# Products of an expert's tile regrouped: sixteen with the weights' high parts, then eight with their low parts

## The chip, the cores and the metric

The kernel runs on one NeuronCore of one Trainium2 chip. The metric is device time in microseconds (us); the kernel before takes 4102.62 us, the median of three runs (4099.51 to 4103.07). The engines are named as in the profile: PE is TensorE (PEld its weight loads), DVE VectorE, ACT ScalarE, POOL GpSimd, SP SyncE.

## The reference

A decoder layer on 2048 tokens of width 1024: modulation, a mixer of GLA and retention heads, and then a mixture of 32 experts of which each token uses 4. The change touches the experts alone:

```python
logits = (hf @ w_router + b_router).astype(jnp.float32)
top_val, top_idx = lax.top_k(logits, TOP_K)              # 4 of 32
weights = jax.nn.softmax(top_val, axis=-1)
gu = lax.ragged_dot(xs, w_gu, group_sizes) + b_gu[sorted_e]       # 1024 -> 2048
gate, up = jnp.split(gu, 2, axis=-1)
gate = jnp.minimum(gate, 7.0); up = jnp.clip(up, -7.0, 7.0)
act = (up + 1.0) * (gate * jax.nn.sigmoid(1.702 * gate))
out = lax.ragged_dot(act, w_down, group_sizes) + b_down[sorted_e] # 1024 -> 1024
```

## The kernel before

**Split products.** A float32 product is made of three on the PE: operand and weight are each split in a high part (a cast to the PE's format, on ACT) and a low part (what is left, subtracted on DVE), and high x high, high x low and low x high are summed in PSUM (`split_product`, lines 116, 117 and 118). The activations are the stationary operand (128x128), the weights move (128x512).

**Groups, tiles, chunks, pieces.** The experts' work is a list of 35 groups; a group is one expert with T = 1 to 4 tiles of 128 token rows. There are 79 tiles. Each group runs six chunks of 512 weight columns: 0 to 3 of `w_gu` (gate, up, gate, up), 4 and 5 of `w_down`. In a chunk each tile takes 8 steps `s` of 3 products, so 24 products on one PSUM bank. A chunk's weights come in four pieces of two steps (512 KB each): SP loads them into a ring of 8 buffers (`load`), ACT casts a piece to `whi` (`weights_hi`, line 1860, signals `hi_done`), DVE subtracts to `wlo` (`weights_lo`, line 1953, signals `lo_done`, which also frees the ring's buffer). `whi` and `wlo` are double: chunk c uses buffer c % 2 (`weights_first` and `weights_split` in the profile). A piece may be cast when the PE has done with the same piece two chunks before, in all tiles; the PE says so with `mm_piece[j]` after the last product of piece j of each tile.

**The PE's program** walks groups, chunks, tiles and steps in an order written out by hand. In the first tile of a chunk it waits for each piece in turn (`lo_done`). Between products it also makes transposes and waits for what they need: the next tile's rows in chunk 0 at `s == 1` (`own_rows`, line 2074, eight transposes); in chunk 2 at `s == 7` the transposes of the first half of the activations (`activations(G, 0, t)`, line 2082, four transposes, waiting for `act_done`, line 1993 on DVE); in chunk 3, tile 1, at `s == 7` those of the second half's tile 0 (`activations(G, 1, 0)`); in chunk 4 at the start of every later tile (`activations(G, 1, t)`). In chunk 4, tile 0, at `s == 4` stand the transposes of the next group's first rows (`next_row`), and, in a group of one tile, `activations(G, 1, 0)` before them. From `s == 4` on chunk 4 reads the activations' second half: the PE waits there for their low part (`alo_done`, line 2010 on DVE, which follows the cast at line 1882 on ACT).

**The other engines' order.** DVE makes in chunk c's turn the four low pieces of chunk c+1 and then reads chunk c's banks (line 1976 for a gate, lines 1987, 1991 and 1993 for an up). After chunk 3 it makes the low part of tile 0's second half (line 2010), two low pieces of chunk 5, the low part of the next rows (line 1959), two more pieces, and then per tile the weighing (line 2022) and line 2010. ACT casts pieces and, at fixed places between them, makes the sigmoid gates (line 1887: after the second piece of chunk 2, and after the second of chunk 4) and the casts of activations (line 1882) and rows (line 1865).

## Time and profile before

| | |
|---|---|
| time, median of three runs | 4102.62 us |
| time, lowest and highest | 4099.51 and 4103.07 us |
| span of the profiled execution | 4097.7 us |
| mean granted clock of the PE, share of full | 0.978 |
| busy: PE, PE weight loads | 3893.5 us (95%), 3198.7 us (78%) |
| busy: DVE, ACT, POOL | 2347.9 us (57%), 1531.9 us (37%), 570.1 us (14%) |

The profiled execution has a span from its first to its last instruction; no time of its own is recorded beside it, and the median of the three runs is 4.9 us above that span. Busy time of the PE counts from the start of a product to its modelled end, and products overlap, so a row's duration (0.39 us) is longer than the distance to the next product's start. The experts' stage lies between 1226.9 and 4032.2 us.

### The profile page before, as it was taken

The page shows a single profiled execution, that of the slowest core. Times are in us where ns is not written, and L with a number is a line of the kernel's source. Part 1 is how long each engine was busy: PE and PEld are TensorE (multiplying, and loading weights), DVE is VectorE, ACT ScalarE, POOL GpSimd, SP SyncE. Part 2 cuts the span into 40 slices and gives each one's busy share as a digit, 9 for nine tenths or more (in the row PEclk, how much of TensorE's full clock was granted, in tenths as well). Part 3 has the DMA queues.
Part 4 walks back from the last instruction along what each step waited for, and adds up shares of the span by engine and source line. Part 5 has one row for each costly group of instructions (what it writes and reads, how often), then busy time and mean ns, then how long its engine had stood idle before and what let it go on. Part 6 is the DMA issues. An engine that isn't in the chain of part 4 may idle for free. (4 is left out here: it accounts for less than half of the span.)

```text
span 4097.7 us, 64304 instructions
## 1 busy us (share of the span) xinstructions
PE 3893.5 (95%) x18356; PEld 3198.7 (78%) x18357; DVE 2347.9 (57%) x3725; ACT 1531.9 (37%) x2258; POOL 570.1 (14%) x600
## 2 busy tenths in 40 slices
PE   7999999898979999999999999999999999999993
PEld 4888788787867878878877788878888788888782
DVE  5263342796775664564675666586555656544752
ACT  3232321572223442333453444364343434322532
POOL 1110110111220111111110201111110211111102
PEclk9999999899989999999999999999999999999997
DMA  6442441764345784565685777597575857544836
GB/s 236 162 134 87 151 144 61 244 213 154 128 148 181 237 285 116 153 233 138 196 280 174 221 243 226 153 344 224 167 233 169 257 170 228 152 135 114 265 102 189
DMA packets 347524, 763.09 MB, mean 186 GB/s; under 512 B 29849, under 2 KB 29906, under 8 KB 342818
## 3 DMA queue, kind: packets, MB, share of 16 engines
q1 hardware_dynamic: 289138, 600.04, 42.8%
q0 software_dynamic: 55120, 151.68, 15.1%
q10 hardware_dynamic: 3200, 10.53, 0.6%
q8 instruction: 37, 0.61, 0.1%
q14 instruction: 29, 0.24, 0.0%
HBM read 653.81 MB, written 108.33 MB: 186 GB/s over the span
## 5 line engine op out<-in xcount | busy, mean ns | idle before, releaser
L1860 ACT CAST weights_split<-weights_raw 128x1024 fp32r<-128x1024 f32 x420 | 432.0, 1055 | 493.9 <-PE tok_bank_acc L118 448.6
L116 PE MATMUL tok_bank_acc<-weights_first,weights_split 128*128 128x512 f32 x1264 | 505.9, 400 | 10.7 <-DVE weights_first L1953 8.4
L1953 DVE TENSOR_TENSOR weights_split<-weights_raw,weights_split 128x1024 fp32r<-128x1024 f32 x420 | 490.5, 1219 | 24.0 <-ACT weights_split L1860 15.7
L116 PE MATMUL tok_bank_acc<-weights_split 128*128 128x512 f32 x1264 | 494.8, 391 | 3.1 <-DVE weights_split L1953 2.8
L1953 DVE TENSOR_TENSOR weights_first<-weights_raw,weights_first 128x1024 fp32r<-128x1024 f32 x416 | 483.7, 1219 | 22.6 <-ACT weights_first L1860 20.2
L1838 POOL DMA_INDIRECT y_rows<-tok_act_row,tok_token x123 | 202.9, 1649 | 2107.9 <-DVE tok_act_row L2022 2058.6
L118 PE MATMUL tok_bank_acc<-weights_first,weights_split 128*128 128x512 f32 x1264 | 494.0, 391 | 0.0
L117 PE MATMUL tok_bank_acc<-weights_first,weights_split 128*128 128x512 f32 x1264 | 493.6, 390 | 0.0
L118 PE MATMUL tok_bank_acc<-weights_split 128*128 128x512 f32 x1264 | 492.1, 389 | 0.0
L117 PE MATMUL tok_bank_acc<-weights_split 128*128 128x512 f32 x1264 | 492.0, 389 | 0.0
L1860 ACT CAST weights_first<-weights_raw 128x1024 fp32r<-128x1024 f32 x416 | 425.5, 1050 | 170.6 <-PE tok_bank_acc L118 122.9
L116 PE MATMUL pro_bank_acc<-pro_w_hi,pro_h_hi 128*128 128x512 f32 x896 | 356.2, 398 | 2.2 <-DVE pro_h_lo L590 2.0
L118 PE MATMUL pro_bank_acc<-pro_w_hi,pro_h_lo 128*128 128x512 f32 x896 | 350.9, 392 | 0.0
L117 PE MATMUL pro_bank_acc<-pro_w_lo,pro_h_hi 128*128 128x512 f32 x896 | 350.8, 392 | 0.0
L2022 DVE SCALAR_TENSOR_TENSOR tok_act_row<-tok_bank_acc,tok_share,tok_g 128x512 f32<-128x512 f32 x123 | 92.1, 749 | 362.4 <-PE tok_bank_acc L118 362.4
L116 PEld LDWEIGHTS tok_bank_acc<-weights_first,weights_split 128*128 128x128 f32 x1264 | 238.0, 188 | 61.4 <-issue 10.9
L116 PEld LDWEIGHTS tok_bank_acc<-weights_split 128*128 128x128 f32 x1264 | 237.3, 188 | 53.6 <-issue 2.5
L118 PEld LDWEIGHTS tok_bank_acc<-weights_first,weights_split 128*128 128x128 f32 x1264 | 237.9, 188 | 50.8
L1987 DVE SCALAR_TENSOR_TENSOR tok_gate_up<-tok_bank_acc,tok_bias 128x512 f32<-128x512 f32 x158 | 108.9, 689 | 292.9 <-PE tok_bank_acc L118 292.9
L118 PEld LDWEIGHTS tok_bank_acc<-weights_split 128*128 128x128 f32 x1264 | 237.3, 188 | 49.8
L117 PEld LDWEIGHTS tok_bank_acc<-weights_split 128*128 128x128 f32 x1264 | 237.4, 188 | 48.3
L1882 ACT CAST tok_a_hi<-tok_bank_ta 128x512 fp32r<-128x512 f32 x158 | 92.6, 586 | 486.8 <-PE tok_bank_ta L2082 486.8
(327 smaller groups left out, 6739.5 us busy)
## 6 DMA issues: line engine op xcount, KB each, us to landing
weights_raw<-in_w_gu SPq DMA_DIRECT2D x560, 512.0 KB
weights_raw<-in_w_down SPq DMA_DIRECT2D x280, 512.0 KB
tok_bias<-in_b_gu SPq DMA_DIRECT2D x35, 1024.0 KB
early_w_raw<-in_w_in POOLq DMA_DIRECT2D x14, 2048.0 KB, 11.1
proj<-pro_stage SPq DMA_DIRECT2D x112, 256.0 KB, 2.0
pro_w_ada<-in_w_ada POOLq DMA_DIRECT2D x64, 256.0 KB, 3.5
mix_late<-proj SPq DMA_DIRECT2D x48, 256.0 KB, 3.7
mod_w_ada<-in_w_ada SPq DMA_DIRECT2D x8, 1024.0 KB, 14.9
```

What stands on the lines that cost most here:

```text
L116: nc.tensor.matmul(out, act_hi, w_hi, start=first, stop=False)
L117: nc.tensor.matmul(out, act_hi, w_lo, start=False, stop=False)
L118: return nc.tensor.matmul(out, act_lo, w_hi, start=False, stop=last)
L1838: pool.indirect_dma_start(out=keep["y"][c - NGU], out_offset=bass.IndirectOffsetOnAxis(ap=token[:, t:t + 1], axis=0), in_=weighted_at(c, t ...
L1860: nc.scalar.copy(whi[c % 2][:, j * SK:(j + 1) * SK], raw[:, n % RAW]).then_inc(hi_done, 1)
L1882: nc.scalar.copy(ahi[:, t, 4 * q:4 * q + 4], ta[:]).then_inc(ahi_done, 1)
L1953: nc.vector.tensor_tensor(wlo[c % 2][:, rows], raw[:, n % RAW], whi[c % 2][:, rows], ALU.subtract).then_inc(lo_done, 1)
L1987: nc.vector.scalar_tensor_tensor(out=gu[:, u], in0=acc[:, bank(c, t)], scalar=1.0, in1=bias[:, column(c):column(c) + N], op0=ALU.add, op1= ...
L2022: nc.vector.scalar_tensor_tensor(out=weighted_at(c, t), in0=acc[:, bank(c, t)], scalar=share[:, t:t + 1], in1=g2[:, cols], op0=ALU.mult, o ...
```

## The change

A tile's 24 products in a chunk are regrouped. The first loop over `s` makes high x high and low x high (16 products), waiting only for the high pieces (`hi_done`); the second loop makes high x low (8 products) and waits there for the low pieces. `mm_piece[j]` is signalled in the second loop. What stood at a value of `s` between the products (transposes and waits) stays at that value of `s` in the first loop. Chunk 1's tile 0 gets a wait for its PSUM bank.

```diff
+        def highs(self, n):
+
+            return self.g * (PIECES * NCH) + n
...
                 for c in range(NCH):
-                    pe.wait_ge(lo_done, G.pieces(PIECES * c + 1))
+                    pe.wait_ge(hi_done, G.highs(PIECES * c + 1))
                     for t in range(GT):
                         with pe.If(G.T > t):
...
                             if t > 0:
                                 pe.wait_ge(read_done, G.chunk_tile(c - 1, t) if c else G.chunks_before(0))
+                            elif c == 1:
+                                pe.wait_ge(read_done, G.chunks_before(0))
                             elif c >= 2:
                                 pe.wait_ge(read_done, G.chunk_tile(c - 2, 0))
                             a_hi, a_lo = (xhi, xlo) if c < NGU else (ahi, alo)
                             for s in range(KD):
-                                if s and s % SK == 0:
-                                    mm.then_inc(mm_piece[s // SK - 1], 1)
-                                    if t == 0:
-                                        pe.wait_ge(lo_done, G.pieces(PIECES * c + s // SK + 1))
+                                if s and s % SK == 0 and t == 0:
+                                    pe.wait_ge(hi_done, G.highs(PIECES * c + s // SK + 1))
                                 if c == 2 and s == KD - 1:
                                     activations(G, 0, t)
...
-                                mm = split_product(nc, acc[:, bank(c, t)], a_hi[:, t, s], a_lo[:, t, s],
-                                                   whi[c % 2][:, s], wlo[c % 2][:, s], s == 0, s == KD - 1)
+                                for a in (a_hi, a_lo):
+                                    nc.tensor.matmul(acc[:, bank(c, t)], a[:, t, s], whi[c % 2][:, s],
+                                                     start=(s == 0 and a is a_hi), stop=False)
+                            for s in range(KD):
+                                if s % SK == 0 and t == 0:
+                                    pe.wait_ge(lo_done, G.pieces(PIECES * c + s // SK + 1))
+                                mm = nc.tensor.matmul(acc[:, bank(c, t)], a_hi[:, t, s], wlo[c % 2][:, s], start=False,
+                                                      stop=(s == KD - 1))
+                                if s % SK == SK - 1 and s < KD - 1:
+                                    mm.then_inc(mm_piece[s // SK], 1)
                             mm.then_inc(mm_done, 1)
```

## Rows read from the trace of the kernel before

**Rows 1.** The page: span, and busy time by engine.

```profile
span 4097.7 us, 64304 instructions
PE 3893.5 (95%) x18356; PEld 3198.7 (78%) x18357; DVE 2347.9 (57%) x3725; ACT 1531.9 (37%) x2258; POOL 570.1 (14%) x600
```

**Rows 2.** Experts' stretch: us; busy PE, PEld, DVE, ACT, POOL; PEclk, DMA share, GB/s.

```profile
1226.90:4032.20 2805.30, 2752.83 (x12632) 2261.89 (x12632) 1652.69 (x1940) 1102.40 (x1308) 388.04 (x341) 1.00 0.64 198
```

**Rows 3.** Groups of instructions: count | busy us, mean ns | idle us before, its releasers.

```profile
L116 PE MATMUL tok_bank_acc<-weights_split 128*128 128x512 f32 x1264 | 494.8, 391 | 3.1 <-DVE weights_split L1953 2.8 <-issue 0.3
...
L1953 DVE TENSOR_TENSOR weights_split<-weights_raw,weights_split 128x1024 fp32r<-128x1024 f32 x420 | 490.5, 1219 | 24.0 <-ACT weights_split L1860 15.7 <-issue 4.3
...
L1860 ACT CAST weights_split<-weights_raw 128x1024 fp32r<-128x1024 f32 x420 | 432.0, 1055 | 493.9 <-PE tok_bank_acc L118 448.6 <-DMA weights_raw<-in_w_gu 39.1 <-DMA weights_raw<-in_w_down 4.3
```

**Rows 4.** Who PE and PEld waited for: us in total, times, longest.

```profile
PE tok_bank_ta L2082 <- DVE tok_act_row L1993: 22.0, 18, 2.8
...
PE tok_bank_acc L116 <- DVE weights_first L1953: 13.5, 16, 1.4
...
PEld tok_bank_acc L116 <- DVE tok_a_lo L2010: 21.9, 34, 0.7
```

**Rows 5.** Timeline of PE, two-tile group, chunk 4: start us, us, instruction, idle before.

```profile
2389.32 0.40 PE L116 MATMUL tok_bank_acc<-weights_first,tok_a_hi 128*128 128x512 f32 x1
...
2392.08 1.03 PE L2074 MATMUL tok_bank_tx<-keep_const,tok_rows 128*128 128x128 f32 x8
...
2396.05 0.48 PE L116 MATMUL tok_bank_acc<-weights_first,tok_a_hi 128*128 128x512 f32 x1
...
2399.35 0.50 PE L116 MATMUL tok_bank_acc<-weights_first,tok_a_hi 128*128 128x512 f32 x1 [0.29 <-DVE tok_a_lo L2010]
```

**Rows 6.** Timeline of DVE in the same chunk.

```profile
2389.68 0.69 DVE L1987 SCALAR_TENSOR_TENSOR tok_gate_up<-tok_bank_acc,tok_bias 128x512 f32<-128x512 f32 x1 [3.47 <-PE tok_bank_acc L118]
...
2391.61 0.69 DVE L2010 TENSOR_TENSOR tok_a_lo<-tok_bank_ta,tok_a_hi 128x512 fp32r<-128x512 f32 x1
...
2398.61 0.68 DVE L2010 TENSOR_TENSOR tok_a_lo<-tok_bank_ta,tok_a_hi 128x512 fp32r<-128x512 f32 x1
```

**Rows 7.** Timeline of ACT, three-tile group, end of chunk 2.

```profile
1966.31 0.59 ACT L1882 CAST tok_a_hi<-tok_bank_ta 128x512 fp32r<-128x512 f32 x1 [5.32 <-PE tok_bank_ta L2082]
1966.79 2.00 ACT L1860 CAST weights_first<-weights_raw 128x1024 fp32r<-128x1024 f32 x2
```

**Rows 8.** Timeline of DVE, same group, chunk 3.

```profile
1975.87 0.69 DVE L1993 SCALAR_TENSOR_TENSOR tok_act_row<-tok_act_row,tok_gate_up 128x512 f32<-128x512 f32 x1
```

**Rows 9.** Timeline of PE, same group: chunk 3's first product, and tile 1's transposes.

```profile
1966.81 0.40 PE L116 MATMUL tok_bank_acc<-weights_split 128*128 128x512 f32 x1
...
1977.05 0.60 PE L2082 MATMUL tok_bank_ta<-keep_const,tok_act_row 128*128 128x128 f32 x4
```

**Rows 10.** Timeline of PE, four-tile group, chunk 3, tile 1.

```profile
3585.59 0.65 PE L2082 MATMUL tok_bank_ta<-keep_const,tok_act_row 128*128 128x128 f32 x4 [0.71 <-DVE tok_act_row L1993]
```

**Rows 11.** Timeline of PE, one-tile group: chunk 4, and the next group's first product.

```profile
2044.63 0.66 PE L2082 MATMUL tok_bank_ta<-keep_const,tok_act_row 128*128 128x128 f32 x4 [0.88 <-DVE tok_act_row L1993]
...
2046.69 0.50 PE L116 MATMUL tok_bank_acc<-weights_first,tok_a_hi 128*128 128x512 f32 x1 [0.44 <-DVE tok_a_lo L2010]
...
2055.82 0.49 PE L116 MATMUL tok_bank_acc<-weights_first,weights_split 128*128 128x512 f32 x1 [0.67 <-DVE weights_first L1953]
```

**Rows 12.** Timeline of DVE, same one-tile group: its start, chunks 3 and 4.

```profile
2018.81 0.75 DVE L2022 SCALAR_TENSOR_TENSOR tok_act_row<-tok_bank_acc,tok_share,tok_g 128x512 f32<-128x512 f32 x1 [4.57 <-PE tok_bank_acc L118]
2020.76 4.63 DVE L1953 TENSOR_TENSOR weights_split<-weights_raw,weights_split 128x1024 fp32r<-128x1024 f32 x4 [1.20 <-ACT weights_split L1860]
...
2042.70 0.68 DVE L1987 SCALAR_TENSOR_TENSOR tok_gate_up<-tok_bank_acc,tok_bias 128x512 f32<-128x512 f32 x1
```

**Rows 13.** Another one-tile group, chunk 4: PE's timeline.

```profile
2156.83 0.79 PE L116 MATMUL tok_bank_acc<-weights_first,tok_a_hi 128*128 128x512 f32 x1
```

**Rows 14.** Stretch around it, columns as in rows 2.

```profile
2155.80:2159.30 3.50, 3.46 (x12) 2.58 (x11) 3.22 (x4) 2.72 (x5) 0.00 (x0) 0.51 1.02 374
```

## The prediction

> **What bounds the kernel now.** I read the page first. PE is busy 95% of 4097.7 us and DVE 57% [rows 1], so PE sets the time; in the experts' 2805.3 us, from 1226.9 to 4032.2, it is busy 2752.8 us at full granted clock [rows 2]. Then the groups by line: x1264 for a pair of chunks is 16 products a tile, hence 79 tiles; x420 casts for the odd chunks is 12 pieces a group, hence 35 groups [rows 3]. Along PE's timeline the bursts of transposes tell the size of each group: 10 groups of one tile, 12 of two, 7 of three, 6 of four (10 + 24 + 21 + 24 = 79).
>
> The distance between products comes from two starts with 45 products between them: 1966.81 to 1977.05 is 10.24 us [rows 9], 0.2276 us each. A tile's 24 products take 5.46 us and the stage's 11,376 products 2589 us; the other 216 us are transposes and waits. Who PE waits for is next: the activations' line 1993 for 22.0 us, the low pieces (even chunks) for 13.5 us, and before PE's weight loads the activations' low part 34 times, 21.9 us [rows 4]. So what the change aims at, the wait for low pieces, is small. It arises in one-tile groups alone, where DVE has about as much to do per chunk (four pieces of 1.22 us [rows 3] and the bank's reading) as PE (5.46 us). In the other 25 groups PE never waits for a weight piece. What is left is to see which waits stand at a value of `s`, since the same `s` now comes after fewer products.
>
> **The change part by part.** The products are as many as before, with one weight load each before and after (PEld and PE have the same count [rows 1, 2]); I cost the new order of products at nothing. Inside a tile three points move against PE's work: `s == 7` comes after 14 products instead of 21 (7 x 0.2276 = 1.59 us earlier), `s == 4` after 8 instead of 12 (0.91 us earlier), `s == 1` after 2 instead of 3 (0.23 us). The work left behind each point grows by as much, so where the awaited thing comes at a fixed time, the tile ends that much later.
>
> (1) Chunk 4, `s == 4`, groups of two or more tiles. In tile 1 of the two-tile group PE starts at 2396.05 and resumes with product 12 at 2399.35, having waited for line 2010 [rows 5]. That low part is DVE's at 2398.61 + 0.68 = 2399.29 [rows 6]. DVE is in one unbroken run there: it starts on chunk 3's last bank at 2389.68, 0.36 us after PE went on to chunk 4 (2389.32), and goes without idle through line 2010 (2391.61), four low pieces, the next rows, one weighing, to the second line 2010 [rows 5, 6]. Nothing in that run waits for PE inside chunk 4 except the next rows' transposes and tile 0's end, both long there. So 2399.35 is fixed by chunk 3's end, and PE has 16 products to do after it instead of 12: +0.91 us. It reaches the wait in time: tile 0 also meets one, as its own low part ends at 2391.61 + 0.69 = 2392.30 while PE, after 8 products and eight transposes, would want it at 2392.08 - 0.91 + 0.83 = 2392.00; that delay of 0.3 us and a restart is used up in the wait of tile 1. All 25 such groups look alike (in the last one PE does not wait in tile 1, but in tile 0, with the same result): 25 x 0.91 = +22.8 us. Tiles 2 and 3 find DVE idle. From four transposes' start through cast and low part to the resumed product are 2046.69 - 2044.63 = 2.06 us [rows 11]; twelve transposes cost tile 0 above 2396.05 - 2392.08 - 12 x 0.2276 = 1.24 us [rows 5], so four cost 0.41, and the low part is there 2.06 - 0.41 = 1.65 us after the tile's start. Eight products end at 1.82: nothing, with 0.2 us to spare.
>
> (2) Chunk 3, tile 1, `s == 7`, waits for line 1993 on DVE. Its chain starts at chunk 2's end: ACT's cast of activations, two casts of pieces (1966.31, then 1966.79 with 2.00 us [rows 7]), the gates, DVE's reads, four low pieces, and the row that ends at 1975.87 + 0.69 = 1976.56 [rows 8]. PE wanted it at 1977.05 [rows 9]; it will want it at 1966.81 + 38 x 0.2276 = 1975.46. The chain moves too. The cast of activations waits for transposes that now come 1.59 us earlier, but the piece casts then wait for `mm_piece` from the second loop: piece 0 after product 18 of the last tile (six before the end) and piece 1 after product 20. A signal is served 0.36 us after the next product's start (from 2389.32 and 2389.68 [rows 5, 6]): 1966.81 - 6 x 0.2276 + 0.36 = 1965.80, so the two casts end at 1967.80 instead of 1968.79. The chain gains 0.99 us and PE needs 1.59. Three tiles: line 1993 ends at 1975.57 against 1975.46, some 0.25 us of stall with the restart, 7 x 0.25 = +1.8 us. Four tiles: already late by 0.71 us idle before the transposes [rows 10], now 1.59 - 0.99 = 0.60 us worse: 6 x 0.60 = +3.6 us. Two tiles: the chain is that of three without the third tile's gate and read (0.69 us at least), so line 1993 ends 1975.57 - 1966.81 - 0.69 = 8.07 us after the chunk's start, and PE wants it at 8.65: nothing. At `s == 7` in chunk 2, tile 1 wants line 2010 of tile 0 after 5.46 + 0.41 + 14 x 0.2276 = 9.06 us; DVE has it after 0.36 + 1.93 (a last bank, as 2389.68 to 2391.61 [rows 6]) + 4.63 (four pieces [rows 12]) + 0.69 = 7.61: nothing.
>
> (3) One-tile groups. In chunk 4 DVE's chain again sets the time: from the group's start (2018.81, 2020.76) it is unbroken through 2042.70 and its line 1993 [rows 12]; PE transposes at 2044.63 and resumes at 2046.69 [rows 11]. Chunk 2's and 3's waits for low pieces in the groups that wait for the DMA lie ahead of this point, so what they give back is waited off here: nothing gained. From 2046.69 to the next group's first product at 2055.82 are 9.13 us [rows 11]: 36 products, 8.19 us, and the wait for the next group's first low piece, 0.67 us idle. After the change: 40 products and 0.1 us of restart, 9.20 us, with the high piece long there. So the wait of 8 such groups is traded for the later work, 8 x 0.07 = +0.6 us. In the other two PE was at half clock behind the stall (resuming at 2156.83, granted clock 0.51 in that stretch [rows 13, 14]) and did not wait at the end; there the full +0.91 counts, 2 x 0.91 = +1.8 us.
>
> (4) The clock. The idle stretch ahead of the resuming product grows by 0.91 us in all ten. Two of ten fell to half clock; that costs half of 2159.30 - 2156.83 = 2.47 us, 1.2 us each. I take two more, +2.4 us; bounds 0 and 8 x 1.2 = +9.9 us. The Trainium skill (TensorE: Matmul & The Clock Gate, HAM oscillation) says that idle gaps between bursts of products drop the clock and that loops should be arranged against them; by that rule alone all ten would fall, which is rival C; the trace so far bears it out in two of ten.
>
> (5) `mm_piece`. Piece 0 is free 12 products (2.73 us) later, piece 1 eight, piece 2 four. ACT then casts all four at the chunk's end: the first from 1.0 us before it, the last done 3.0 us after. DVE begins the chunk after next's low pieces only when it has read the last bank, and needs the fourth high piece at 0.36 + 0.7 + 3 x 1.15 = 4.5 us: 1.5 us of cover, nothing. If that cover were gone, each chunk of a one-tile group would lose 1 us or so (rival below). The gate behind the second piece of chunk 2 comes some 1.5 us later in large groups, with 5 us and more until anyone wants it.
>
> (6) Small things: the wait added for chunk 1's bank is for a read that DVE made at 2018.81, one chunk earlier [rows 12]: nothing. `own_rows` one product earlier: nothing, except in the first group, where PE waits for its rows anyway and has one product more left: +0.3 us. In a chunk's first tile four waits are added; where they are met, rows before show no price.
>
> Sum: 22.8 + 1.8 + 3.6 + 0.6 + 1.8 + 2.4 + 0.3 = +33.3 us. On the span of 4097.7 that is 4131.0; with the 4.9 us between span and median, 4135.9. I take 4136 us.
>
> **The rivals.**
> A. DVE's chain in one-tile groups starts earlier. PE ends a chunk two products after the last low piece instead of six; if DVE's reads were what waits for that, PE's waits for line 1993 and for low pieces would go: 22.0 + 13.5 us [rows 4], and 0.16 us (0.39 - 0.2276, the overlap of records) for each of their 34 times, 41 us. Against 22.8 + 1.8 + 3.6 of cost that is -13 us, 4090 us. It decides only if DVE is idle before line 1987 of such a group; the run from 2020.76 shows it isn't [rows 12]. 4%.
> B. The activations' low part isn't late at `s == 4` after all, because ACT or DVE reach it sooner with the next rows' transposes coming 0.9 us earlier: then only (2) and (4) are left and part of it, some 4 to 8 us, say 4108 us. The unbroken DVE run speaks against it. 5%.
> C. Every one-tile group falls to half clock, 8 x 1.2 = 9.9 us in place of my 2.4: 4143 us, more if larger groups fall too. 14%.
> D. High casts are late: `mm_piece` costs ACT's cover, 4 chunks x 10 groups x 1 us = +40 us, 4176 us. For it: ACT already waits 448.6 us for PE before these casts [rows 3], so that these do start with the signal; against it the 1.5 us worked out. 7%.
> The forecast itself: 70%.
>
> **How the numbers follow.** The forecast's own bounds: (2) between 0 and 11 us, (4) between 0 and 9.9, (1) is firm; 4126 to 4147. The range of 4124 to 4150 holds the forecast and C, 84%, less a little for their tails; A, B and D are outside. A measurement can tell about 0.2%, 8 us, from no change. A is faster (4%), B within (5%), the rest slower (91%).
>
> **What the profile of the changed kernel would show.** For (1): in chunk 4 tile 1, the first product after the wait for line 2010 is number 8, with 1.2 us idle or so, still 10.0 us after chunk 4's start; the waits of weight loads for line 2010 grow from 21.9 us to about 45. For (2): the total of line 2082's waits for line 1993 grows by some 15 us, most of it in one-tile groups; three-tile groups newly among them. For (3): no waits for low pieces at all, and 9.2 us from resuming to the next group. For (4): more slices under full clock. For (5): DVE's idle before line 1953 caused by ACT stays near 36 us; if it grows by tens, D holds. The forecast is wrong if products are not 0.2276 us apart in the new order, or if DVE's run in chunk 4 is broken.

## The result and the profile after

The changed kernel takes 4133.1 us (median of four runs, 4131.64 to 4134.79) against 4101.07 us of the kernel before (four runs on the same chip): a ratio of 1.0081, 95% interval 1.0068 to 1.0093. It is slower by 0.8%, 32 us. The profiled execution took 4134.79 us with a span of 4133.1 us, 35.4 us more than the span of before.

The page of the changed kernel, its span and busy times, against [rows 1]:

```profile
span 4133.1 us, 65249 instructions
PE 3907.1 (95%) x18356; PEld 3206.3 (78%) x18357; DVE 2347.6 (57%) x3725; ACT 1508.6 (37%) x2258; POOL 562.8 (14%) x600
```

PE and PEld have the same counts as before. The products are the same; PE waits more. Who it waits for, in us in total, times and longest, against [rows 4]:

```profile
PE tok_bank_ta L2086 <- DVE tok_act_row L1997: 35.1, 18, 4.3
PE tok_bank_acc L2149 <- DVE tok_a_lo L2014: 24.0, 43, 0.9
...
PE tok_bank_acc L2149 <- ACT weights_first L1864: 8.5, 5, 1.9
```

```profile
PEld tok_bank_acc L2149 <- DVE tok_a_lo L2014: 42.8, 56, 1.3
```

(Lines are shifted by four: 2014 is line 2010 of before, 1997 is 1993, 2086 is 2082, 1864 is 1860.) PE no longer waits for low pieces. The waits of its weight loads for the activations' low part have grown from 21.9 us to 42.8, and PE's own waits for the row of line 1993 from 22.0 us to 35.1.

Chunk 4 of the same two-tile group as in [rows 5] (PE's timeline: start us, us, instruction, idle before):

```profile
2401.22 0.39 PE L2149 MATMUL tok_bank_acc<-weights_first,tok_a_hi 128*128 128x512 f32 x1
...
2403.04 1.04 PE L2078 MATMUL tok_bank_tx<-keep_const,tok_rows 128*128 128x128 f32 x8
2404.26 0.50 PE L2149 MATMUL tok_bank_acc<-weights_first,tok_a_hi 128*128 128x512 f32 x1 [0.18 <-DVE tok_a_lo L2014]
...
2408.36 0.48 PE L2149 MATMUL tok_bank_acc<-weights_first,tok_a_hi 128*128 128x512 f32 x1
...
2410.07 0.39 PE L2149 MATMUL tok_bank_acc<-weights_first,tok_a_lo 128*128 128x512 f32 x1
2411.25 0.50 PE L2149 MATMUL tok_bank_acc<-weights_first,tok_a_hi 128*128 128x512 f32 x1 [0.79 <-DVE tok_a_lo L2014]
```

and DVE's, against [rows 6]:

```profile
2401.58 0.69 DVE L1991 SCALAR_TENSOR_TENSOR tok_gate_up<-tok_bank_acc,tok_bias 128x512 f32<-128x512 f32 x1 [4.05 <-PE tok_bank_acc L2154]
...
2410.51 0.68 DVE L2014 TENSOR_TENSOR tok_a_lo<-tok_bank_ta,tok_a_hi 128x512 fp32r<-128x512 f32 x1
```

PE resumes at 2411.25, 10.03 us after chunk 4 began; before it was 2399.35 - 2389.32 = 10.03 us. DVE's run is the same to 0.1 us. What differs is that before twelve products had been done at that point and now eight.

To see where the stage's time went I took, group by group, the starts of each chunk's first product from PE's timeline of both kernels, and summed what each chunk has become longer:

| groups | chunk 2 | chunk 3 | chunk 4 | chunk 5 | all six chunks |
|---|---|---|---|---|---|
| 10 of one tile | +14.4 | -8.5 | +10.4 | -6.8 | +9.3 us |
| 12 of two | +0.1 | +0.2 | +10.9 | 0.0 | +11.1 us |
| 7 of three | +0.2 | +0.9 | +6.4 | 0.0 | +7.8 us |
| 6 of four | +0.1 | +2.6 | +5.5 | 0.0 | +7.9 us |

Together 36.1 us, in a single pair of traces. The experts' stage begins 1.1 us earlier in the second of them, and what lies behind it takes 0.4 us more. Chunk 4 of the 25 larger groups is 22.8 us of it.

### The profile page after: what moved, and what is told of

It is laid out like the page before. It is cut to its first block and busy times, and to the rows that moved or that the text cites. A ratio compares the mean times of both kernels' runs of the same rounds, so it can differ in the third digit from the quotient of the medians.

```text
span 4133.1 us, 65249 instructions
## 1 busy us (share of the span) xinstructions
PE 3907.1 (95%) x18356; PEld 3206.3 (78%) x18357; DVE 2347.6 (57%) x3725; ACT 1508.6 (37%) x2258; POOL 562.8 (14%) x600
## 5 line engine op out<-in xcount | busy, mean ns | idle before, releaser
L2149 PE MATMUL tok_bank_acc<-weights_first,weights_split 128*128 128x512 f32 x2528 | 638.9, 397 | 11.6 <-ACT weights_first L1864 8.5
L1864 ACT CAST weights_split<-weights_raw 128x1024 fp32r<-128x1024 f32 x420 | 418.5, 1054 | 612.2 <-PE tok_bank_acc L2154 575.0
L2149 PE MATMUL tok_bank_acc<-weights_split 128*128 128x512 f32 x2528 | 605.5, 390 | 0.0
L2149 PEld LDWEIGHTS tok_bank_acc<-weights_first,weights_split 128*128 128x128 f32 x2528 | 467.7, 189 | 105.9 <-ACT weights_first L1864 11.2
L1864 ACT CAST weights_first<-weights_raw 128x1024 fp32r<-128x1024 f32 x416 | 414.5, 1048 | 297.7 <-PE tok_bank_acc L2154 253.1
L1957 DVE TENSOR_TENSOR weights_split<-weights_raw,weights_split 128x1024 fp32r<-128x1024 f32 x420 | 490.0, 1218 | 22.2 <-ACT weights_split L1864 18.5
L1957 DVE TENSOR_TENSOR weights_first<-weights_raw,weights_first 128x1024 fp32r<-128x1024 f32 x416 | 482.5, 1218 | 20.2 <-ACT weights_first L1864 15.7
L2154 PE MATMUL tok_bank_acc<-weights_first,weights_split 128*128 128x512 f32 x1264 | 316.7, 393 | 0.0
L2154 PE MATMUL tok_bank_acc<-weights_split 128*128 128x512 f32 x1264 | 312.9, 390 | 0.0
L2149 PE MATMUL tok_bank_acc<-weights_first,tok_a_hi 128*128 128x512 f32 x632 | 260.0, 411 | 24.8 <-DVE tok_a_lo L2014 24.0
L2154 PEld LDWEIGHTS tok_bank_acc<-weights_first,weights_split 128*128 128x128 f32 x1264 | 239.1, 189 | 52.6
L2149 PE MATMUL tok_bank_acc<-weights_first,tok_a_lo 128*128 128x512 f32 x632 | 249.1, 394 | 0.0
L2149 PE MATMUL tok_bank_acc<-weights_split,tok_a_hi 128*128 128x512 f32 x632 | 245.8, 389 | 0.0
```

The costliest lines, as they stand in the source:

```text
L1864: nc.scalar.copy(whi[c % 2][:, j * SK:(j + 1) * SK], raw[:, n % RAW]).then_inc(hi_done, 1)
L1957: nc.vector.tensor_tensor(wlo[c % 2][:, rows], raw[:, n % RAW], whi[c % 2][:, rows], ALU.subtract).then_inc(lo_done, 1)
L2149: nc.tensor.matmul(acc[:, bank(c, t)], a[:, t, s], whi[c % 2][:, s], start=(s == 0 and a is a_hi), stop=False)
L2154: mm = nc.tensor.matmul(acc[:, bank(c, t)], a_hi[:, t, s], wlo[c % 2][:, s], start=False, stop=(s == KD - 1))
```

## The experiments

Each edit is against the changed kernel unless it says otherwise. Times are medians; the ratio is to the kernel before, run on the same chip in the same rounds (4098.5 to 4100.0 us in them).

**Chunk 4 alone back in the old order.**

```diff
+                                if c == NGU:
+                                    if s % SK == 0 and t == 0:
+                                        pe.wait_ge(lo_done, G.pieces(PIECES * c + s // SK + 1))
+                                    mm = split_product(nc, acc[:, bank(c, t)], a_hi[:, t, s], a_lo[:, t, s],
+                                                       whi[c % 2][:, s], wlo[c % 2][:, s], s == 0, s == KD - 1)
+                                    if s % SK == SK - 1 and s < KD - 1:
+                                        mm.then_inc(mm_piece[s // SK], 1)
+                                    continue
...
-                            for s in range(KD):
+                            for s in range(KD if not (c == NGU) else 0):
```

> The changed kernel with chunk 4 alone back in triples per step (the wait for the activations' low part after 12 products again), all other chunks in the new order. My theory: the cost is the products left behind that wait. Groups of two or more tiles lose 25 x 0.91 = 22.8 us less; one-tile groups 0.91 us less each, and keep the freedom from the low-piece wait at the next group, so 9.1 us less; two to five us less for the clock. Together 34 us under the changed kernel (4133.1): 4099 us, between 4096 and 4102, a ratio of 0.9995 to before. Rival N, the new order costs something in every product or chunk: five sixths of the loss stay, 4128 us. Rival D, weight buffers released late hold up the high casts: the loss stays too, 4128 us or more.

Measured: 4103.97 us, ratio 1.0013 (1.0003 to 1.0022). The waits of weight loads for the low part are below those of before:

```profile
PEld tok_bank_acc L116 <- DVE tok_a_lo L2014: 16.0, 24, 0.7
```

Five chunks of six are in the new order here and some five sixths of the loss is gone, so rivals N and D fall. My number was 5 us too low. I had left out of it the 3.5 us of chunk 3 in three- and four-tile groups, which this kernel keeps (+1.1 and +2.7 us in its trace); the rest isn't accounted for.

**The mirror image: chunk 4 alone in the new order.** The same edit with `c != NGU` in both places.

> The mirror image: triples per step in all chunks except chunk 4, which is in the new order. My theory: 22.8 us in the groups of two or more tiles, 8 x 0.07 + 2 x 0.91 = 2.4 us in one-tile groups and 1 to 5 us for the clock, so 27 to 30 us over before, 4129 us (4125 to 4132). Rivals N and D: a sixth of the loss, some 4106 us.

Measured: 4129.37 us, ratio 1.0074 (1.0057 to 1.0091). Chunk 4 of the larger groups is 10.9 + 6.4 + 5.5 = 22.8 us longer than before, as in the changed kernel, and chunks 1 to 3 of these are as before to 0.1 us. The one-tile groups sum to +10.4 us in this trace, more than the expectation has for them.

```profile
PEld tok_bank_acc L2157 <- DVE tok_a_lo L2014: 40.8, 53, 1.3
```

One chunk in the new order makes nearly all the loss.

**`mm_piece` in the first loop.**

```diff
                                 for a in (a_hi, a_lo):
-                                    nc.tensor.matmul(acc[:, bank(c, t)], a[:, t, s], whi[c % 2][:, s],
-                                                     start=(s == 0 and a is a_hi), stop=False)
+                                    mm = nc.tensor.matmul(acc[:, bank(c, t)], a[:, t, s], whi[c % 2][:, s],
+                                                          start=(s == 0 and a is a_hi), stop=False)
+                                if s % SK == SK - 1 and s < KD - 1:
+                                    mm.then_inc(mm_piece[s // SK], 1)
...
-                                if s % SK == SK - 1 and s < KD - 1:
-                                    mm.then_inc(mm_piece[s // SK], 1)
```

> The changed kernel with mm_piece signalled in the first loop, after the last product that reads the high piece: pieces 0 to 2 are free for the next high cast after 4, 8 and 12 products instead of 18, 20 and 22. My theory: only the chain to line 1993 in chunk 3 gains, so the stall at the transposes of tile 1 goes in three-tile groups (7 x 0.12 us) and shrinks by 0.4 us in four-tile groups, 3.4 us together: 4130 us (4128 to 4133). Rival D: late release costs single-tile groups a good part of the 32 us, then 4110 us or less.

Measured: 4127.45 us, ratio 1.0066 (1.0049 to 1.0083). In the trace chunk 3 is as before in four-tile groups (0.0 us in place of +2.6) and 0.2 us shorter in three-tile groups (in place of +0.9); chunk 4 keeps its 22.7 us, and the one-tile groups sum to +8.3 us. So the late release is what makes the cost of step (2) (3.7 us between these two traces), and rival D, the large form of it, falls. The median is 2.5 us below my number; those of the kernel before differ by as much from one experiment to the next (4098.5 to 4101.1 us).

**The transposes of chunks 2 and 3 back at product 21.**

```diff
-                                if c == 2 and s == KD - 1:
-                                    activations(G, 0, t)
-                                if c == NGU - 1 and t == 1 and s == KD - 1:
-                                    activations(G, 1, 0)
...
                             for s in range(KD):
+                                if c == 2 and s == 5:
+                                    activations(G, 0, t)
+                                if c == NGU - 1 and t == 1 and s == 5:
+                                    activations(G, 1, 0)
```

> The changed kernel with the transposes of chunks 2 and 3 (and their waits) moved from step 7 of the first loop to step 5 of the second, which is product 21, where they stood before. My theory: chunk 3 of three- and four-tile groups is as before (3.5 us less than the changed kernel), and the two one-tile groups that wait for the DMA no longer stall 3 us at product 14 of chunk 2 nor fall to half clock there, 2 to 5 us less: 4127 us (4123 to 4130). If those two groups are held by the DMA alone, only the 3.5 us: 4130 us.

Measured: 4131.04 us, ratio 1.0077 (1.0060 to 1.0094), the second alternative. Chunk 3 of three and four tiles is as before (0.0 us); the two one-tile groups that wait for the DMA are still 2.0 and 2.5 us longer than before, so nothing shows that the transposes' place is their cause.

**Chunk 0 alone in the new order**, the kernel before otherwise (the first edit with `c > 0`).

> The kernel before with chunk 0 alone in the new order (high pieces first), the one place where the PE waited 0.85 us for a low piece behind a one-tile group. My theory: that wait goes after 8 of the one-tile groups, and the gain stays where the next group has several tiles (6 of 8) and is waited off where it has one: 6 x 0.85 = 5.1 us less than before, a ratio of 0.9988; nothing elsewhere. Rival: the gain is given back at the next wait in all of them, a ratio of 1.000.

Measured: 4099.77 us, ratio 1.0000 (0.9991 to 1.0009). The rival is right on the time, but not on the way. In five of the eight groups that waited, chunk 5 with the idle time behind it is as before to 0.1 us: the gain never comes. In the other three it is 0.4 to 0.7 us shorter, and there chunk 4 is 1.3 to 1.5 us longer, with a stretch at half clock. Behind the one-tile group of [rows 11], DVE's reading of chunk 4's bank (line 2026) and the first product of the next group stand like this:

```profile
2051.42 0.74 DVE L2026 SCALAR_TENSOR_TENSOR tok_act_row<-tok_bank_acc,tok_share,tok_g 128x512 f32<-128x512 f32 x1
```

```profile
2054.96 0.72 PE L2157 MATMUL tok_bank_acc<-weights_first,weights_split 128*128 128x512 f32 x2 [0.61 <-issue]
```

```profile
L2113 PEldq COMPARE_BRANCH  x3: 202/202/208, 2052.4 to 2053.0; - x3
L2093 PEldq COMPARE_BRANCH  x1: 169/169/169, 2053.6 to 2053.6; - x1
```

```profile
2050.01 2.35 DVE L1953 TENSOR_TENSOR weights_split<-weights_raw,weights_split 128x1024 fp32r<-128x1024 f32 x2
2052.28 0.74 DVE L2022 SCALAR_TENSOR_TENSOR tok_act_row<-tok_bank_acc,tok_share,tok_g 128x512 f32<-128x512 f32 x1
```

In chunk 5 the sequencer stands for each low piece in turn. DVE's last of them is done at 2052.36, and at 2052.4 the sequencer takes three branches past the tiles that this group doesn't have, with PE still at work on products handed over earlier. At 2053.6 stands the loop's turn, which carries the wait at the end of each group for `read_done` of chunk 4's first bank; then come the turn itself and the reading of the next group's word, and at 2055.82 the product [rows 11]. DVE's reading was over at 2053.0, half a microsecond before the sequencer came to that wait, and the next group's first low piece at 2054.16, before it came to the wait for that at 2055.3. So PE waits for neither. It stands idle because 3.4 us of sequencer instructions lie between chunk 5's last low piece and the next group's product, and PE's products in hand cover 2.6 us of them: the last starts 2.3 us after the branches begin. The expectations of the runs that follow still take the end wait for the cause.

**That end wait taken out of the kernel before** (the wait for chunk 0's first low piece guards the bank as well, since DVE makes it after the reading).

```diff
-                pe.wait_ge(read_done, G.chunk_tile(NGU, 0))
                 pe.nop()
```

> The kernel before without the PE's wait at a group's end for the reading of chunk 4's first bank (the wait for the next group's first low piece, which DVE makes after that reading, guards the bank as well). The run with chunk 0 alone in the new order gained nothing, so the idle time behind a one-tile group is not the low piece. New theory: the PE's sequencer stands at that end wait until line 2022 is done (2053.02 in the trace of before) and only then makes the loop's turn, and the first product comes 2.8 us later (2055.82). Without the wait the turn is made ahead of time, the idle 0.85 us behind eight one-tile groups goes, and stays gone where the next group has several tiles: 5 to 7 us less than before, a ratio of 0.9986. Old theory, the low piece (done at 2054.16): it could give 0.85 us too only if the turn cost nothing; if the idle time stays, neither holds and the ratio is 1.000.

Measured: 4094.95 us, ratio 0.9991 (0.9982 to 1.0000). In the eight groups chunk 5, with the idle time behind it, is 0.56 to 0.63 us shorter; 0.26 us of idle time stays. The sequencer's branches and the product in the same group:

```profile
L2113 PEldq COMPARE_BRANCH  x3: 202/202/208, 2049.8 to 2050.3; - x3
```

```profile
2052.57 0.49 PE L116 MATMUL tok_bank_acc<-weights_first,weights_split 128*128 128x512 f32 x1
```

2.8 us instead of 3.4. The wait itself was met in the kernel before, so what went are its instructions: three that work out its value and the branch that carries it, 0.58 us of the sequencer's time. The 0.26 us that stay are what 2.8 us of sequencer instructions leave uncovered when they begin 2.3 us ahead of the last product's start.

**Both together: chunk 0 new, and a signal from POOL in place of the end wait** (kernel before otherwise; POOL already waits for that reading before it writes the rows out).

```diff
-                            pool.sem_inc(wait_carrier, 1)
+                            pool.sem_inc(bank_read if (c, t) == (NGU, 0) else wait_carrier, 1)
...
                                 pe.wait_ge(xlo_done, G.before * 2 + (2 * t + 4))
+                                if t == 0:
+                                    pe.wait_ge(bank_read, g + 1)
...
-                pe.wait_ge(read_done, G.chunk_tile(NGU, 0))
                 pe.nop()
```

> The kernel before with chunk 0 alone in the new order and the same signal from POOL in place of the end wait. Neither edit alone gave the full 0.85 us (new order alone: nothing; end wait alone: 0.58 us of it). Together they should: no idle time behind the eight one-tile groups, 5 to 7 us less than before, a ratio of 0.9985; against 0.9991 for the end wait alone. If the two are one and the same wait, nothing beyond 0.9991.

Measured: 4097.36 us, ratio 0.9996 (0.9987 to 1.0006): no gain that the measurement can tell. In the trace the idle time is gone behind four of the eight groups (chunk 5 shorter by 0.84 to 0.89 us) and shrinks by 0.55 to 0.58 us behind the other four. The four in which it is gone are those in which PE ran at half clock behind chunk 4's wait (chunk 4 is 1.5 to 1.7 us longer there): slower products leave the sequencer farther ahead. In the other four the sequencer needs 2.9 us from the branches to the product and begins 2.4 us ahead of the last product's start, as with chunk 0 alone. POOL's signal does not hold the product: in the group of [rows 11] it is given at 2050.75, and the product starts at 2053.00.

**Eight extra products in the wait of one-tile groups.**

```diff
                                         with pe.If(G.T < 2):
+                                            pe.wait_ge(alo_done, G.pair_tile(1, t) - 1)
+                                            for _ in range(8):
+                                                nc.tensor.matmul(ta[:].rearrange("p a b -> p (a b)"), ahi[:, 0, 0],
+                                                                 whi[0][:, 0], start=True, stop=True)
                                             activations(G, 1, t)
```

> The changed kernel with eight extra products (128x512, into the bank of the transposes, their sums never read) in one-tile groups ahead of the wait for line 1997 in chunk 4, 1.8 us of work inside an idle time of 2.3 us or more. If the clock term is real and comes from that idle time, the half-clock stretches behind it (four of them in the changed kernel's trace) go and 3 to 4 us with them: 4129 us (4127 to 4132). If the stretches have another cause they stay, and the time is 4133 us.

Measured: 4130.18 us (4126.99 to 4135.78), ratio 1.0071 (1.0056 to 1.0087). Of the four half-clock stretches behind chunk 4's wait two are gone and two stay (in groups where 6.7 and 6.8 us lie between the product ahead of the wait and the one behind it, of which 1.8 us are filled). The one-tile groups sum to +8.8 us against +9.3. This does not decide it: the price of the clock is small, the extra products themselves cost 0.6 us in one group and 1.3 us in each of the two that wait for the DMA, and such stretches come and go between traces (step 4 below).

**The order by need**, from the kernel before. Chunk 4: the first four steps whole (12 products), then high x high and high x low of the last four (8), which need only the cast, and last the four with the low part; chunk 3's transposes after tile 1's last product; chunk 0 high pieces first.

```diff
+                            if c == 0:
+                                order = [(s, k) for s in range(KD) for k in (hh, lh)] + [(s, hl) for s in range(KD)]
+                            elif c == NGU:
+                                order = ([(s, k) for s in range(4) for k in (hh, hl, lh)]
+                                         + [(s, k) for s in range(4, KD) for k in (hh, hl)]
+                                         + [(s, lh) for s in range(4, KD)])
+                            else:
+                                order = [(s, k) for s in range(KD) for k in (hh, hl, lh)]
...
+                                    if c == NGU and s == KD // 2:
+                                        pe.wait_ge(ahi_done, G.pair_tile(1, t) - 1)
...
+                                if c == NGU and n == 20:
+                                    pe.wait_ge(alo_done, G.pair_tile(1, t))
...
+                                if c == NGU - 1 and t == 1 and n == 23:
+                                    mm.then_inc(mm_done, 1)
+                                    activations(G, 1, 0)
```

> From the kernel before, the order turned the way the findings point. Chunk 0 high pieces first. Chunk 4: twelve products of the first four steps, then the eight that need only the high part of the activations' second half (waiting for the cast), and last the four that need its low part. Chunk 3: the transposes of tile 1 after its last product instead of at product 21. Theory: groups of two or more tiles lose their 0.34 to 0.45 us stall in chunk 4, 10 us; four-tile groups 0.68 us each in chunk 3, 4 us; one-tile groups resume 0.7 us earlier and skip the wait for the low piece, 12 us. 26 us less than before: a ratio of 0.9937 (0.9920 to 0.9955). If the resuming product is held by something else (DVE's run, the PSUM bank), half of it or less: 0.997.

Measured: 4081.63 us (4080.53 to 4083.59), ratio 0.9957 (0.9942 to 0.9972): faster than both kernels. Chunk 4 of the larger groups is 5.8 + 3.4 + 2.7 = 11.8 us shorter than before, chunk 3 of the four-tile groups 3.4 us. The missing third is in the one-tile groups: chunk 4 gains 0.7 us in most, and the idle time behind chunk 5 grows by as much (from 0.83 us to 1.59 in the group of [rows 11]; idle time is counted here from one product's start to the next, less 0.23 us). This, with chunk 0 alone, led to the end wait.

**By need, chunk 0 old, without the end wait**; and **by need with POOL's signal**.

> The kernel ordered by need (its chunk 4 and chunk 3), with chunk 0 back in triples and without the PE's wait at a group's end. There the idle time behind a one-tile group had grown from 0.85 to 1.59 us, which ate what chunk 4 gained. If the turn behind the end wait is the cause, both go: eight groups by 1.5 us, less two that have a one-tile group behind them, 9 to 12 us under the kernel by need (4081.6), so 4071 us, a ratio of 0.9932 to before. If not, the ratio stays at 0.9957.

> The kernel ordered by need (chunk 0 high pieces first again), the wait at a group's end taken out and its guard put behind the turn: POOL signals when chunk 4's first bank has been read, and the PE waits for that signal ahead of the next group's first product. In the kernel by need without the end wait 0.97 us of idle time stayed behind eight one-tile groups; there the low piece of chunk 0 was next in line, with the instructions behind its wait. If so it goes now: 8 x 0.97 = 7.8 us less than 4078.4, of which two groups may give theirs back: 4072 us (4070 to 4075), a ratio of 0.9937. If something else holds the first product (POOL's signal, the rows), 4078 us.

Measured: 4078.40 us, ratio 0.9950 (0.9935 to 0.9965), and 4080.29 us, ratio 0.9956 (0.9939 to 0.9972). The first is the best median of all, but their intervals overlap with that of the kernel by need alone. Of the 9 to 12 us that the end wait was to give, 3 came. The idle time behind the one-tile group falls from 1.59 us to 0.97 in the one and to 1.10 in the other, so the low piece is not what stands next there. The second kernel's branches and product:

```profile
L2121 PEldq COMPARE_BRANCH  x3: 202/202/208, 2045.5 to 2046.1; - x3
```

```profile
2048.47 0.72 PE L2167 MATMUL tok_bank_acc<-weights_first,weights_split 128*128 128x512 f32 x2 [0.94 <-issue]
```

The same group in seven kernels, in us. The first column runs from the end of DVE's low part of the activations (line 2010 of before) to the first of the three branches; the second from there to the next group's first product:

| kernel | low part to branches | branches to product | idle ahead of the product |
|---|---|---|---|
| before | 5.80 | 3.39 | 0.83 |
| chunk 0 alone new | 5.80 | 3.39 | 0.77 |
| changed | 5.78 | 3.48 | 0.00 |
| before, no end wait | 5.80 | 2.81 | 0.26 |
| by need | 5.80 | 3.43 | 1.59 |
| by need, no end wait | 5.80 | 2.81 | 0.97 |
| by need, POOL's signal | 5.80 | 2.95 | 1.10 |

Neither column depends on how many products PE has left. Behind its low part DVE makes the four low pieces of chunk 5 and the next rows in one run, and the branches begin 0.05 to 0.07 us after the last of these pieces is done, in all ten one-tile groups of each of these kernels but two of the changed one. This is why the order by need gains nothing here: PE goes on earlier, but the sequencer gets through chunk 5 only as the low pieces come, and the next group's product comes 9.2 us after the low part, as before. With the changed kernel's 40 products PE itself needs the 9.2 us.

## Why the prediction came out

4136 us were predicted with a range of 4124 to 4150, and 4133.1 us measured. By its steps:

(1) **Chunk 4, `s == 4`: right.** 22.8 us were forecast and 22.8 found, with the resuming product at the same 10.03 us after the chunk's start. Shown from both sides by the two runs on chunk 4. Tile 0's new wait, forecast as 0.3 us, is there too (2404.26, 0.18 us idle), and is used up in tile 1's. Rival B falls with it. The waits of weight loads for line 2010 were to reach about 45 us; they are 42.8.

(2) **Chunk 3, `s == 7`: the mechanism right, the size off.** 0.60 us in each four-tile group were forecast and 0.40 to 0.47 found; 0.25 in each three-tile group, and 0.12 to 0.21 found; 5.4 us in the sum, 3.5 in the trace. The mis-sized term is the hand-over from `mm_piece` to ACT, which I took as 0.36 us after the next product's start, from a DVE row. The three-tile group of [rows 7] to [rows 9], after (ACT, PE and DVE):

```profile
1973.46 2.00 ACT L1864 CAST weights_first<-weights_raw 128x1024 fp32r<-128x1024 f32 x2 [0.35 <-PE tok_bank_acc L2154]
```

```profile
1974.65 0.39 PE L2149 MATMUL tok_bank_acc<-weights_split 128*128 128x512 f32 x1
...
1983.36 0.65 PE L2086 MATMUL tok_bank_ta<-keep_const,tok_act_row 128*128 128x128 f32 x4
```

```profile
1982.54 0.69 DVE L1997 SCALAR_TENSOR_TENSOR tok_act_row<-tok_act_row,tok_gate_up 128x512 f32<-128x512 f32 x1
```

The cast starts 1.19 us ahead of chunk 3, not 1.01, so the chain gains 1.17 us (its row ended 9.75 us after the chunk's start and now 8.58), not 0.99. The four-tile group of [rows 10] shows the stall grown from 0.71 us to

```profile
3612.49 0.65 PE L2086 MATMUL tok_bank_ta<-keep_const,tok_act_row 128*128 128x128 f32 x4 [1.15 <-DVE tok_act_row L1997]
```

That the late `mm_piece` makes this cost is shown by the run that signals it early.

(3) **One-tile groups: the sum right, its reason wrong.** In the group of [rows 11] and [rows 12] PE resumes at 2055.66 and the next group starts at 2064.87:

```profile
2053.60 0.66 PE L2086 MATMUL tok_bank_ta<-keep_const,tok_act_row 128*128 128x128 f32 x4 [1.91 <-DVE tok_act_row L1997]
...
2055.66 0.50 PE L2149 MATMUL tok_bank_acc<-weights_first,tok_a_hi 128*128 128x512 f32 x1 [0.44 <-DVE tok_a_lo L2014]
...
2064.87 0.44 PE L2149 MATMUL tok_bank_acc<-weights_first,weights_split 128*128 128x512 f32 x1
```

9.21 us against 9.20 forecast, and the waits of chunks 2 and 3 are waited off in chunk 4 as said (1.6 us less in chunk 3 of one such group, 2.6 more in chunk 4). But the 0.83 to 0.89 us that went were not a wait for the next group's low piece. In both kernels PE's sequencer needs 9.1 to 9.2 us from the resuming product to the next group's first (5.7 us until chunk 5's last low piece is there, 3.4 us of instructions behind it, as in the table above). The 36 products of before take 8.2 us, so PE stood idle; the 40 of the changed kernel fill the time. I had read the releaser that the profile named as the cause. Rival A falls: DVE's run in these groups is unbroken as before.

(4) **The clock: this pair of traces shows neither its direction nor its share.** I took four half-clock stretches behind chunk 4's wait where before had two; there are four, two of them in the same groups, and two more, 13.7 and 10.2 us long, that begin in chunk 2 of the groups that wait for the DMA. But the number changes from trace to trace: kernels with the old chunk 4 have one, one, two, four and six such groups, those with the new one four, four, six and seven. These are more on the whole, but two against four in one pair of traces doesn't show that the longer idle time made them. Nor did it grow by 0.91 us in all ten: from product to product the stretch is 0.7 to 2.5 us longer in eight groups and 1.25 us shorter in the two that wait for the DMA. One of the four, as PE's timeline and the windows over it (us; busy PE, PEld, DVE, ACT, POOL; PEclk, DMA share, GB/s) show it:

```profile
3276.74 0.79 PE L2149 MATMUL tok_bank_acc<-weights_first,tok_a_hi 128*128 128x512 f32 x1
```

```profile
3269.00:3274.60 5.60, 2.08 (x11) 1.43 (x10) 5.28 (x7) 3.88 (x4) 0.00 (x0) 1.00 1.05 387
3274.60:3278.00 3.40, 3.40 (x15) 3.11 (x14) 2.00 (x3) 1.50 (x3) 0.00 (x0) 0.50 1.04 386
```

PE stood idle for 3.5 of 5.6 us, then runs at 1.2 GHz for 3.4 us. Not all ten groups fell, so rival C doesn't hold. The rule of the Trainium skill (TensorE: Matmul & The Clock Gate, HAM oscillation) that idle gaps bring the clock down agrees with four of the eight longer stretches here (4.2 to 7.2 us from product to product) and not with the other four. The one-tile groups sum to +9.3 us in the pair of traces against 4.8 forecast. 4.9 us of that are the two groups that wait for the DMA in chunk 2 (+2.6 and +2.2 us). They keep some 2 us each with the transposes moved back, and one of them shows +3.2 us when chunk 0 alone is changed and the kernel takes no longer: single traces of these groups differ by that much, and what the change does to them stays open.

(5) **`mm_piece` otherwise: right.** DVE's idle time before its low pieces that ACT ends is 34.2 us after (18.5 + 15.7) and was 35.9 before. (6) held: chunk 0 of the first group is 0.4 us longer, 0.3 were forecast.

The sum, 33.3 us, met 32 us measured and 35.4 us of span with errors of both signs: (2) 2 us too high, (3) and (4) 4.5 us too low in the one pair of traces. That it came out this close is in part luck. The forecast's own bounds, 4126 to 4147, don't follow from its terms either: with (2) and (4) at nothing the sum is 4128, with both at their upper bound 4149.

## What to carry to other kernels

When products are regrouped, everything that stands between them moves as well: list each wait and transpose by how many products stand ahead of it, and where its releaser comes at a fixed time, each product moved from ahead of it to behind it is paid in full (here 4 x 0.23 us in 25 groups). So order the work by when its operands come, in every place: in chunk 4 the late operand was the activations' low part and not the weights', and the kernel that puts exactly that last, with two smaller moves, is 0.4% faster. A releaser named by the profile is the last event it knows of. Before calling it, or a wait in the code, the cause, look when the engine's own sequencer came to that wait and when the signal had come: here the signal was there half a microsecond earlier, and the time was the sequencer's own instructions, begun late because of an earlier wait that cost PE nothing by itself.

## What the runs showed of the hardware that I had not expected

Behind a one-tile group PE's sequencer has 21 instructions that the profile does not count as busy between the last product and the next group's first: branches past the missing tiles (0.20 us each), the end wait, the loop's turn, the reading of a word (0.30 us) and register work. They take 3.39 to 3.44 us in the kernel before; without the four of the end wait 2.81. The end wait found its signal given in all ten one-tile groups, 0.5 us or more earlier: its branch starts 0.06 us behind the instruction ahead of it, with no gap for a wait. That DVE's reading ends 2.8 us ahead of the product in several kernels is no cause: the reading and the sequencer's branches both follow DVE's last low piece of chunk 5.

The turn costs nothing while the sequencer is far enough ahead. In a two-tile group of the kernel before it takes the branches at 1403.9, with the last product at 1407.69, and the next group's product follows 0.23 us behind that. In a one-tile group it stands for chunk 5's last low piece until 2.3 us ahead of the last product's start, while PE still has products in hand.

A signal after a product was served by ACT 0.40 us after the start of that product (1973.06, worked back from 1974.65 at 0.2276 us each), and by DVE 0.59 us after it at a chunk's end (2389.09 to 2389.68); one hand-over is no measure for the other.
